# Routing tokens to experts and back: by DMA through memory instead of by one-hot products

### Which function is being tuned?

```python
def moe_swiglu(h, w_router, b_router, w_in, w_out):
    logits = jnp.einsum('btd,de->bte', h, w_router) + b_router
    top_v, top_i = lax.top_k(logits, TOP_K)            # TOP_K = 2
    gates = jax.nn.softmax(top_v, axis=-1)
    dense_gate = jnp.sum(jax.nn.one_hot(top_i, N_EXPERTS) * gates[..., None], axis=-2)
    out = jnp.zeros(h.shape, F32)
    for e in range(N_EXPERTS):
        gu = h @ w_in[e]                               # 1024 x 7168
        act = jax.nn.silu(gu[..., :3584]) * gu[..., 3584:]
        out = out + dense_gate[..., e:e + 1] * (act @ w_out[e])   # 3584 x 1024
    return out
x = x + gt2[:, None, :] * rms_norm(f, P['g_post_ffn'][l])          # after it
```

### What does the change do?

Expert rows live in a new array `rows` in memory, with 288 rows for each expert and a spare part. GpSimd clears it in three transfers during the second layer's attention (ScalarE waits for them before the out projection). Six indexed transfers write every token's row to the places of its two experts. For the first expert the one-hot gather stays. For each later one GpSimd loads 144 rows, and TensorE turns them with 16 transposes inside the output stage of the expert ahead (after its third chunk). The output product of wide experts now has the tokens stationary and 512 columns of weights moving; the up to 16 tokens beyond 128 are products of their own, in four column groups. Output rows are copied from PSUM as they are and stored by seven transfers over the expert's input rows; which rows they hit depends on whether the expert is narrow or wide. After the last expert, six indexed transfers fetch the two rows of each token; ScalarE and VectorE scale them by the gates, add, norm, and add the residual with tokens on partitions, and SyncE stores the outputs. The turning of the choice, the output transposes, `combine` and the running sum `fT` are gone. A second pass, where needed, always takes the path for 144 tokens.

```diff
+ROWS = CAP * MAXPASS
+TRASH = (NE + 1) * ROWS
+STORES = 7
...
+            nc.gpsimd.memset(zeros, 0.0).then_inc(z_set, 1)
+            gp.wait_ge(z_set, 1)
+            every = rows.rearrange("(r p) d -> p r d", p=96)
+            for i, m in ((0, 10), (10, 10), (20, 9)):
+                gp.dma_start(every[:, i:i + m, :], zeros[0:96, :].unsqueeze(1).broadcast_to([96, m, D])).then_inc(s_zero, 16)
+            gp.wait_ge(s_zero, 3 * 16)
...
+            gp.wait_ge(htok_cp, 6)
+            gp.wait_ge(dest_rdy, 1)
+            for t, (t0, n) in enumerate(TILES):
+                for w in range(2):
+                    gp.indirect_dma_start(rows[:, :], rows_at(dest[0:n, 3 * w + t:3 * w + t + 1]), htok[t][0:n, :], None).then_inc(s_place, 16)
+            gp.wait_ge(s_place, 6 * 16)
+            gp.wait_ge(off_rdy, 1)
+
+            def tokens_in(row):
+                gp.dma_start(xtk, rows[bass.ds(row, P), :]).then_inc(e_tok, 16)
+                gp.dma_start(xtk_rest, rows[bass.ds(row + P, EXTRA), :]).then_inc(e_tok, 16)
+
+            def rows_out(row, row1, col1, row2):
+                gp.dma_start(rows[bass.ds(row, 64), 0:512], o_half[0][0:64, :]).then_inc(e_st, 16)
+                gp.dma_start(rows[bass.ds(row1, 64), bass.ds(col1, 512)], o_half[0][64:128, :]).then_inc(e_st, 16)
+                gp.dma_start(rows[bass.ds(row2, P), 512:1024], o_half[1]).then_inc(e_st, 16)
+                for c in range(4):
+                    gp.dma_start(rows[bass.ds(row + P, EXTRA), 256 * c:256 * c + 256], o_rest[32 * c:32 * c + EXTRA, :]).then_inc(e_st, 16)
...
+            for e in range(NE):
+                gp.wait_ge(e_gat, e + 1)
+                tokens_in((e + 1) * ROWS)
+                row1, col1, row2 = offset(e, NE * ROWS - 64), offset(NE + e, 512), offset(2 * NE + e, TRASH)
+                gp.wait_ge(e_ocA, e + 1)
+                gp.wait_ge(e_ocV, e + 1)
+                rows_out(e * ROWS, row1, col1, row2)
+            gp.wait_ge(e_st, 16 * STORES * NE)
...
+                    gp.indirect_dma_start(r_at[t][w][0:n, :], None, rows[:, :], rows_at(dest[0:n, 3 * w + t:3 * w + t + 1])).then_inc(s_back[t], 16)
...
+            def turn_tokens(idx):
+
+                pe.wait_ge(e_tok, 32 * (idx - 1))
+                for k in range(KD):
+                    tp(bank(k // 4, P, 128 * (k % 4)), xtk[:, 128 * k:128 * k + 128], ident)
+                for k in range(KD):
+                    last = tp(bank(2, EXTRA, EXTRA * k), xtk_rest[:, 128 * k:128 * k + 128], ident[0:EXTRA, 0:EXTRA])
+                last.then_inc(e_gat, 1)
...
-                    if j == 2:
-                        turn_choice(it, cols)
...
-                        for k in range(KD):
-
-                            last = mm(bank(5 + k // 3, cols, CAP * (k % 3)), w[:, i, 128 * k:128 * k + 128], act,
-                                      start=(q == 0 and i == 0 and k % 3 == 0), stop=(q == FCH - 1 and i == 3),
-                                      skip_group_check=True)
-                        if q == 0 and i == 0:
+                        first, final = q == 0 and i == 0, q == FCH - 1 and i == 3
+                        for d in range(2):
+                            last = mm(bank(5 + d), act[:, 0:P], w[:, i, 512 * d:512 * d + 512], start=first, stop=final)
+                        if first:
                             last.then_inc(e_t, 1)
+                        for c in range(4 if cols > P else 0):
+                            last = mm(ps[32 * c:32 * c + EXTRA, 512 * 7:512 * 7 + 256], act[:, P:CAP], w[:, i, 256 * c:256 * c + 256],
+                                      start=first, stop=final)
                     last.then_inc(e_o, 1)
...
+                    if q == 2:
+                        pe.wait_ge(e_act, NFE * it + (NFE + 4))
+                        turn_tokens(idx)
...
+            def body(it, p_, cols, again=True):
 
                 ffn_in(it, cols)
-                pe.wait_ge(e_pcp, it + 1)
                 if cols:
-                    wide_out(it, cols)
+                    wide_out(it, it + p_ + 2, again, cols)
                 else:
-                    narrow_out(it)
-                gather(it + p_ + 2, not cols)
-                if cols:
-                    out_transposes(it, cols)
-                combine(it, cols)
+                    narrow_out(it, it + p_ + 2, again)
 
...
-            pe.wait_ge(e_add, 64 * npass + 2)
-            sums(7)
-
-            for kk in range(2):
-                pe.wait_ge(x_upd, 24 + 4 * kk + 4)
-                for t, (t0, n) in enumerate(TILES):
-                    for k in range(4):
-                        last = tp(bank(3 * kk + t, 128, 128 * k, n), xT[:, 4 * kk + k, t0:t0 + n], ident)
-                    last.then_inc(y_tp, 1)
...
+            def first_scaled(t):
                 n = TILES[t][1]
-                act.wait_ge(y_tp, i + 1)
-                fn(htok[t][0:n, 512 * kk:512 * kk + 512], bank(i, 512, 0, n), ACT.Copy).then_inc(y_cp, 1)
+                act.wait_ge(s_back[t], 32)
+                fn(r_at[t][0][0:n, :], r_at[t][0][0:n, :], ACT.Copy, scale=gate[0:n, t, 2:3]).then_inc(y_g, 1)
+
+            def root(t):
+                n = TILES[t][1]
+                act.wait_ge(y_f, t + 1)
+                fn(squares[0:n, :], r_at[t][0][0:n, :], ACT.Square, accum_out=ss[0:n, t, 0:1]).then_inc(y_q, 1)
+                act.wait_ge(y_q, t + 1)
+                fn(ss[0:n, t, 1:2], ss[0:n, t, 0:1], ACT.Sqrt, scale=1.0 / D, bias=cst[0:n, C_EPS:C_EPS + 1]).then_inc(y_s, 1)
...
+            def mixed(t):
+                n = TILES[t][1]
+                dve.wait_ge(s_back[t], 32)
+                dve.wait_ge(y_g, t + 1)
+                V.scalar_tensor_tensor(out=r_at[t][0][0:n, :], in0=r_at[t][1][0:n, :], scalar=gate[0:n, t, 3:4], in1=r_at[t][0][0:n, :],
+                                       op0=ALU.mult, op1=ALU.add).then_inc(y_f, 1)
+
+            def normed(t):
+                n = TILES[t][1]
+                f, y = r_at[t][0][0:n, :], r_at[t][1][0:n, :]
+                dve.wait_ge(y_s, t + 1)
+                link(V.reciprocal(ss[0:n, t, 2:3], ss[0:n, t, 1:2]))
+                dve.wait_ge(y_tp, 5 if t == 2 else 4)
+                c = ps[0:n, 512 * 4:512 * 6] if t == 2 else ps[0:n, 512 * 6:512 * 8]
+                link(V.scalar_tensor_tensor(out=f, in0=f, scalar=ss[0:n, t, 2:3], in1=c, op0=ALU.mult, op1=ALU.mult))
+                x = x_last if t == 2 else ps[0:n, 1024 * t:1024 * t + 1024]
+                V.tensor_tensor(y, f, x, ALU.add).then_inc(y_cp, 1)
```

More of the change, by code:

```diff
@@ L295, in build @@
         actT = z[:, a_at:a_at + FCH * 256].rearrange("p (j n) -> p j n", j=FCH)
-        oeT = z[:, a_at:a_at + KD * CAP].rearrange("p (k n) -> p k n", k=KD)
         tail = big[:, TAIL:NSLOT * SLOT + MIX]
         hsel = tail[:, 0:KD * CAP].rearrange("p (k n) -> p k n", k=KD)
-        putT = [tail[:, KD * CAP:KD * CAP + NT], tail[0:EXTRA, KD * CAP + NT:KD * CAP + 2 * NT]]
+        place_at = KD * CAP
+        dprod = tail[:, place_at:place_at + 48].rearrange("p (w t n) -> p w t n", w=2, t=3)
+        dpos = tail[:, place_at + 48:place_at + 72].rearrange("p (t n) -> p t n", t=3)
+        destf = tail[:, place_at + 72:place_at + 78].rearrange("p (w t) -> p w t", w=2)
+        dest = tail[:, place_at + 80:place_at + 86].bitcast(I32)
+        offf = tail[0:1, place_at + 96:place_at + 136].rearrange("p (w n) -> p w n", w=5)
+        offs = tail[0:1, place_at + 144:place_at + 168].bitcast(I32)
         rt = tail[:, KD * CAP + 2 * NT:2048]
         sil = [gqkv[:, 0:256], gqkv[:, 256:512]]
-        otok = [work[:, 0:512], work[:, 512:1024], work[0:EXTRA, 1024:2048]]
-        rest_rows, rest_put = work[:, 1024:2048], tail[:, KD * CAP + NT:KD * CAP + 2 * NT]
-        gpl = work[:, 2 * D:2 * D + 2]
+        o_half = [work[:, 0:512], work[:, 512:1024]]
+        o_rest = work[:, 1024:1280]
+        zeros = work[:, 2304:3328]
+        xtk = work[:, 2304:3328]
+        post_last = o_or_q[:, D + 3 * PICK:D + 3 * PICK + KD * NS].rearrange("p (k n) -> p k n", k=KD)
+        xtk_rest = work[0:EXTRA, 3328:4352]
+        r_at = [[wslot(0)[:, 2048 * t + 1024 * w:2048 * t + 1024 * w + D] for w in range(2)] for t in range(2)]
+        r_at.append([wslot(1)[:, 1024 * w:1024 * w + D] for w in range(2)])
+        x_last, squares = wslot(1)[0:NS, 2048:3072], wslot(1)[:, 3072:4096]
         cnt_i = work[0:1, 2 * D + 8:2 * D + 16].bitcast(I32)
@@ L460, in copy_fill @@
             return copy(kb[:, 512 * f:512 * f + w], bank(5 + n % 3, w))
+        rows = nc.dram_tensor("expert_rows", (TRASH + 96 * 2, D), F32, kind="Internal").ap()
         block = ctx.enter_context(nc.Block())
@@ new lines, in _, with rows_at @@
+            gp.wait_ge(z_set, 1)
[3 more added lines that the diff above has]
+            gp.wait_ge(s_zero, 3 * 16)
+            def rows_at(i):
+                return bass.IndirectOffsetOnAxis(ap=i, axis=0)
+            gp.wait_ge(htok_cp, 6)
+            gp.wait_ge(dest_rdy, 1)
```

(170 more changed lines are left out.)

84 lines of the change are left out of this document (31 added, 53 removed).

### What does the profiler show before the change?

How to read it: one execution, slowest core, us unless ns; L and a number is a source line. 1 busy time by engine, 2 the same in 40 slices (tenths; PEclk the granted TensorE clock), 3 DMA queues, 4 the chain that set the end, 5 groups by cost and what they waited for, 6 DMA issues and landing times.

```text
span 1975.9 us, 31587 instructions
## 1 busy us (share of the span) xinstructions
PE 1782.5 (90%) x13617; PEld 1355.8 (69%) x13618; DVE 418.1 (21%) x1260; ACT 331.1 (17%) x1000; POOL 53.3 (3%) x99
## 2 busy tenths in 40 slices
PE   5998989999999998979999988699999899998874
PEld 3556666767777646759997454399985599964532
DVE  2133434220000317450101111101012111021204
ACT  3223324220000216431101111000001010010102
POOL 1012110000000000000000000000000000000000
PEclk9989989999999997879999999899999899999997
DMA  9446878474335760424787999976759987889990
GB/s 350 160 140 209 293 271 294 165 244 144 116 88 160 267 165 1 171 85 170 270 328 260 400 389 393 395 277 260 293 210 396 393 312 310 312 298 403 386 400 31
DMA packets 252026, 504.34 MB, mean 255 GB/s; under 512 B 6953, under 2 KB 65497, under 8 KB 251746
## 3 DMA queue, kind: packets, MB, share of 16 engines
q1 hardware_dynamic: 248066, 495.49, 69.6%
q0 software_dynamic: 3808, 6.61, 1.1%
HBM read 499.05 MB, written 3.02 MB: 254 GB/s over the span
## 4 chain that ended last, share of the span: by engine, by line
PE 72%; DMA 10%; SPq 10%; DVE 3%; issue 2%; ACT 1%; POOL 0%; DVEq 0%
PE ps L1283 16%; PE ps L1155 9%; PE ps L1333 8%; PE ps L738 8%; DMA big<-in_w_moe_out 6%; PE ps L1265 6%; SPq L584 4%; SPq L580 3%; PE ps L798 3%; PE ps L1230 3%; DMA big<-in_w_ada 2%; PE ps L1176 2%; DMA big<-in_w_moe_in 2%; PE ps L704 2%; PE ps L1317 1%
## 5 line engine op out<-in xcount | busy, mean ns | idle before, releaser
L1283 PE MATMUL ps<-big 128*128 128x128 f32 (+1 forms) x2688 | 319.9, 283 | 15.3 <-issue 15.3
L1283 PEld LDWEIGHTS ps<-big 128*128 128x128 f32 x2688 | 318.4, 195 | 16.8 <-issue 16.8
L1265 PE MATMUL ps<-big 128*64 128x256 f32 x2240 | 257.2, 386 | 25.4 <-DMA big<-in_w_moe_in 20.5
L1265 PEld LDWEIGHTS ps<-big 128*64 128x64 f32 x2240 | 163.9, 139 | 108.3 <-DMA big<-in_w_moe_in 25.0
L1155 PE MATMUL ps<-work,big 128*128 128x288 f32 x704 | 172.8, 409 | 2.7 <-ACT work L1473 2.7
L1473 ACT ACTIVATE gqkv<-ps 128x144 f32<-128x144 f32 (+1 forms) x238 | 67.7, 311 | 614.3 <-PE ps L1283 311.3
L1155 PEld LDWEIGHTS ps<-work,big 128*128 128x128 f32 x704 | 134.7, 192 | 40.3 <-issue 3.0
L2305 DVE TENSOR_TENSOR z<-ps,gqkv 128x256 f32<-128x256 f32 x224 | 69.0, 334 | 437.2 <-ACT gqkv L1473 437.2
L1317 PE MATMUL ps<-big,z 128*64 128x512 f32 x560 | 127.7, 598 | 35.7 <-DMA big<-in_w_moe_out 34.2
L1333 PE MATMUL ps<-z,big 128*128 128x128 f32 (+1 forms) x1344 | 155.6, 279 | 2.3 <-issue 2.3
L1333 PEld LDWEIGHTS ps<-z,big 128*128 128x128 f32 x1344 | 155.1, 191 | 2.8 <-issue 2.8
(11 more groups left out here) (311 smaller groups left out, 1592.8 us busy)
## 6 DMA issues: line engine op xcount, KB each, us to landing
big<-in_w_moe_in SPq DMA_DIRECT2D x112, 2048.0 KB, 14.3
big<-in_w_moe_out SPq DMA_DIRECT2D x56, 2048.0 KB, 20.2
big<-in_w_ada SPq DMA_DIRECT2D x24, 2048.0 KB, 9.5
big<-in_w_ffd_in SPq DMA_DIRECT2D x22, 1024.0 KB, 7.8
big<-in_w_ffd_out SPq DMA_DIRECT2D x8, 1408.0 KB, 6.9
big<-in_cache_b_k SPq DMA_DIRECT2D x4, 2048.0 KB, 7.8
big<-in_cache_mla_ckv SPq DMA_DIRECT2D x64, 128.0 KB, 2.5
big<-in_cache_b_v SPq DMA_DIRECT2D x4, 2048.0 KB, 17.0
```

The source lines that it names most:

```text
L1265: last = mm(ps[64 * a:64 * a + 64, 512 * b + 256 * g:512 * b + 256 * g + 256], hsel[:, k, 0:NARROW], w[:, k, 256 * a:256 * a + 256], start ...
L1283: last = mm(bank(b, cols, 256 * g), w[g][:, k, 128 * i:128 * i + 128], hsel[:, k, 0:cols], start=(k == 0), stop=(k == KD - 1))
```

### How fast was the old version?

| what | before |
|---|---|
| time, median of 3 runs | 1971.23 us (1969.99 to 1982.43) |
| the profiled execution's own time | 1977.58 us |
| its span | 1975.9 us |
| mean granted TensorE clock | 0.958 |
| PE busy | 1782.5 us (90%) |
| DVE, ACT, POOL busy | 418.1, 331.1, 53.3 us |
| read from HBM, written | 499.05 MB, 3.02 MB |
| chain that ended last: PE, DMA, SP's queue | 72%, 10%, 10% |

### What happened to the run time?

The edit saved 1.2% of the run time.

| what | before | after |
|---|---|---|
| time, median of 6 runs | 1973.25 us (1969.99 to 1982.43) | 1951.72 us (1942.90 to 1959.55) |
| ratio to before, 95% interval | | 0.9882 (0.9848 to 0.9915) |
| the profiled execution: time, span | 1977.58, 1975.9 us | 1951.7, 1950.2 us |
| mean granted TensorE clock | 0.958 | 0.955 |
| read from HBM, written | 499.05, 3.02 MB | 506.13, 21.50 MB |

What follows compares the result with a forecast made beforehand. TensorE was taken to bound the three wide experts, weights the five narrow ones. Wide experts 29, narrow 6, row traffic minus 13 and the end 10 gave 32 us gained, so 1939 us, range 1912 to 1962.

Steps and rivals of the forecast that it cites:

- a wide expert gains the whole of what TensorE drops, about 10 us: Wide experts, TensorE-bound: gather, output transposes and combine leave, 16 transposes come; about 10 us each, 1.3 more from the choice.
- the wide expert with more than 128 tokens pays about 5 us: Output product of the one wide expert over 128 tokens: its separate 16-row products were to cost about 5 us.
- behind a narrow expert TensorE's saved time is worth nothing, or 3 us before a wide one: After narrow experts: 9.7 us dropped, but weights arrive no sooner; nothing before a narrow one, 3 us before wide, twice: 6.
- row traffic costs 13 us: Row stores and loads, 1.2 MB an expert, take 3 us where weights bind; five narrow experts, minus 13 us.
- the end shrinks by 10 us: After the last output product: 42.8 us become about 32 with seven row stores, six indexed fetches and norm by token.
- Clearing the rows hides under attention: Second layer's attention: clearing 11.4 MB of rows should hide under it, with no time counted in the sum.

### Why was the prediction near, and what was mis-sized?

The forecast was 1939 us, 32 us faster, with a range of 1912 to 1962; the kernel took 1951.7 us, about 21.5 us faster. The direction, the range and the main mechanism were right; two terms of the sum were too kind. At 1.2% the gain stays under the 2% that "faster" meant in the forecast's chances, so what came is the outcome that it gave 0.17 ("same"), and not the 0.74 of "faster".

**The main cause.** The gain comes mainly from the stretch between the last output product of a wide expert (over 64 tokens) and the next expert's first product. Gather, transposes, scaling and combine had kept TensorE there for 12.9 to 17.4 us; after the change the narrow expert starts at once. It counts because the narrow experts are bound by weights and the transfers depend on slots that TensorE frees: behind the first wide expert the DMA engines fell 11.7 us short of full in the 20 us before, and after it they are full from the second window of 5 us on. Putting TensorE work back into that stretch alone shows it: 9.6 us behind each of the three wide experts gave 1959.3 us, and twice as much gave 1993.9 us, more than the kernel before. By the prices that these two runs give, the 12.9, 17.4 and 13.2 us that the change took away are worth an estimated 6.4, 10.9 and 8.1 us; measured, the stretches from a wide expert's last output product to the next expert's last chunk fell by 6.8, 11.2 and 8.3 us.

**Step: a wide expert gains the whole of what TensorE drops, about 10 us.** Nearly, but for a reason that the step did not see. The transfers have freed slots to fill for the first microseconds, so the first 9.6 us of TensorE work put back there cost 3.1 to 4.4 us an expert and the next 9.4 us cost 8.5 to 9.4. The stretch from a wide expert's end to the narrow one's last chunk fell from 94.5, 98.7 and 94.6 us to 87.6, 87.5 and 86.4, with 2 to 3 us of row traffic already paid in it.

**Step: the wide expert with more than 128 tokens pays about 5 us.** This is the step that failed most. Its output stage grew from 55.1 to 70.8 us, by 15.7 where about 5 had been counted, and its whole stage, which also lost the turning of the choice, by 12.9 us. Without the separate products for the up to 16 tokens beyond 128 the kernel took 1929.6 us, 19.5 us less. The four column groups do run side by side, but they save too little: the eight records of 256 columns that belong to one slice of 128 features add 0.73 us to it, and at the rate of the full-width records (48 records of 512 columns in 20.87 us) eight in a row would take 1.74 us. The Trainium skill, "TensorEngine Tiling (Array Packing)", section "Performance Considerations", has this as column tiling, four-fold where the stationary side has 32 columns; the trace agrees that the groups overlap, at 2.4-fold. Over 28 slices that is 20.4 us, where the old form had paid 55.1 us for all 144 tokens against 50.3 us for 128, so 4.9 us for the same 16. No run kept the old form for this expert alone.

**Step: behind a narrow expert TensorE's saved time is worth nothing, or 3 us before a wide one.** Right in kind. With 9.6 us of products that nobody uses behind every narrow expert, 48 us in all, the kernel took 1952.0 us, 0.3 us more by the medians and 2.8 us by the ratios. Part of that is a balance: ahead of the two wide experts that follow a narrow one these products cost 2.7 and 0.7 us, and the wide expert's input products took 1.7 and 1.8 us less, at a granted clock of 1.00 where it had begun with 0.78 and 0.81. In the change itself the stretches before the next wide expert fell by 9.2 and 2.5 us instead of 3 each, and the 6 us beyond the forecast ahead of the first of them are luck: the 9.2 hold the 8.28 us pause of the kernel before that the profile does not explain; whether it belongs to every execution stays open, and it may be why the profiled spans differ by 25.7 us and the medians by 21.5.

**Step: row traffic costs 13 us.** Right, though 3 us for each of five narrow experts make 15, not the 13 that the sum took. The second narrow expert of a pair, which is bound by weights from end to end, took 112.9 and 112.8 us before and 116.3 and 115.9 after, 3.1 to 3.4 us more. With an eighth of the rows moved it took 114.3 and 114.2, and the kernel 1938.8 us, 11 to 13 us less. Only rows were taken away; the transfers, the waits and their order stayed. The Trainium skill, "DMA: Bandwidth & Descriptors", section "Issuing engines are not separate DMA queues", says that transfers of all issuing engines run on the same 16 engines and interleave; the trace agrees, as seven eighths of the rows, issued by GpSimd, delayed the weights, issued by SyncE, by 1.7 to 2.9 us an expert.

**Step: the end shrinks by 10 us.** It shrank by 1.6 us, from 42.8 to 41.2. The forecast had put about 20 us on the thirteen transfers, and they took 18.2 us from the last output product until the second tile's rows were back; that left 12 us for the norm by token and the end, which took 23.0. The three tiles pass in turn through ScalarE and VectorE, in operations of 1.0 to 1.3 us each, so that from the second tile's rows to the last store's issue it is 13.0 us, and the 10.0 us behind the last store's issue are much the same as before. No run tried another order of this stage.

**Clearing the rows hides under attention.** Right: the last of the three clearing transfers lands 49.4 us after its issue at 741.2, TensorE is busy 44.3 us from 739 to 792 with it and 44.2 without, and the first expert starts 0.9 us later than before, less than its start varies between the traces (896.0 to 902.1 us).

### What carries over to other kernels?

Where weights stream through slots, ask of every microsecond that TensorE saves whether the transfers stood still in it: here it was worth next to nothing behind weight-bound experts, and behind a TensorE-bound expert with a weight-bound one after it what the transfers regained, beyond the slots they still had to fill. Rows that leave the tensor engine for memory compete with those weights, so count their bytes at the weights' rate: seven eighths of the large row transfers, of 1.2 MB an expert, cost 1.7 to 2.9 us. Be wary of making a few rows past a full tile a product of their own against all the weights: here the up to 16 tokens of one expert cost 19.5 us, nearly as much as the change had gained.

### What was not expected of the hardware?

- Two rates of the weight stream: in weight-bound stretches chunks of input weights arrive every 5.42 us (1173.97 to 1179.39 in the kernel after) and chunks of output weights every 5.12 us (1244.44 to 1249.56), at 387 and 409 GB/s in the windows. The runs that a transfer reads are 512 values long in the one and 1,024 in the other; whether that is the reason was not tried.
- An indexed fetch of 128 rows is issued in 0.86 to 0.98 us on GpSimd, with 0.30 us to the next, where a direct transfer takes 0.55 us. The six fetches landed 5.3 us after their issue, in the median.
